# Operand chunks of 1280 bytes, tokens at byte 64 of 256, and weight slabs moved by 192 bytes

## The chip, the cores and the metric

The kernel runs on one core of a Trainium2 chip. The metric is the device time of one execution in microseconds (us); lower is better. The core has five engines with their own instruction streams: TensorE (PE, with its weight loads listed apart as PEld), VectorE (DVE), ScalarE (ACT), GpSimd (POOL) and SyncE (SP, which here only issues transfers). All matrix products read their two operands from SBUF, 128 partitions of on-chip memory, and add into PSUM.

## The reference

Three layers over 16 meta tokens and 256 tokens of width 1024, all in float32. Cut to what matters:

```python
h = concat([meta_tokens, x])                       # 272 tokens (the padding to 384 is never seen)
# block 1
proj = rmsnorm(h, norm1) @ w_in                    # pool, forgetting and stick-breaking attention inputs
h = h + concat([y_pool, y_fox, y_sb]) @ w_out
a = rmsnorm(h, norm2)
h = h + (silu(a @ w_gate) * (a @ w_up)) @ w_down   # width 2816
h = rmsnorm(h, final_norm)[NMETA:]                 # 256 tokens from here on
# block 2, two layers: mixer_ab (convolution, attention), then mixer_c (gated recurrence)
x = x + mixer(rmsnorm(x, mix_norm))
x = x + square(relu(rmsnorm(x, mlp_norm) @ w_up)) @ w_down   # width 4096
return rmsnorm(x, final_norm_2)
```

## The kernel before

The activations lie transposed: a chunk is 128 channels (partitions) by 256 or 272 tokens, and the model width is KC = 8 chunks. The weights come as 275 slabs of 512 KB, each [128, 8, 128], in the order of use, through a ring of R = 4 buffers. For each slab SP loads `raw`, ACT rounds it into `whi` (L513), and DVE writes the rest, raw - whi, into `wlo` (L929). The activations are split in the same way, into `ahi` and `alo` (normed inputs of a product, 8 chunks) or `hidhi` and `hidlo` (hidden activations of an MLP, two chunks in turn). A product in float32 is then three matmuls of the rounded type: whi by hi, whi by lo, wlo by hi. The helper `three` (its lines are L1363, L1364 and L1365) issues them in this order, each with a weight load of 128 x 128.

A slab is used in one of two ways. `column` makes one chunk of the output: 8 times `three`, chunk k of the slab by chunk k of `ahi` and `alo`. `row` adds into all 8 output chunks: 8 times `three`, chunk j of the slab always by the same moving operand, which is one chunk of `hidhi`/`hidlo` (`hidden_row`) or of `ahi`/`alo` (`operand_row`, the three output projections OUT1, OUT2 and OUT3). `first_columns` makes the first two columns of a stage together, in an order of its own (L1391 and L1397). So a slab is 24 matmuls. The MLP loops take columns and rows in turn; in MLP1 two columns (gate and up) go with one row.

The stages in order of time: IN1 with the attention of block 1 and OUT1; MLP1; IN2 with convolution and attention, and OUT2; MLP2; IN3 and OUT3; MLP3. The moving operand has 256 columns of 4 bytes, except in 16 slabs of IN1, which take all 272 tokens.

Where the operands lie. The allocator places the buffers one behind the other in the order of the `sb(...)` calls, at multiples of 32 bytes; the first, `raw`, begins at byte 16,512 of each partition, which is 128 past a multiple of 256. `raw`, `whi` and `wlo` take 16,384 bytes each, so every slab, and every 512-byte chunk of weights in it, begins at byte 128 of 256. `ahi` and `alo` also begin at byte 128 of 256; their chunks are T1 = 272 elements, or 1088 bytes, which is 64 past a multiple of 256, and the 256 tokens of a chunk begin 64 bytes into it. So the moving operand of chunk k begins at byte 192, 0, 64, 128 (of 256) for k = 0, 1, 2, 3, and again for k = 4 to 7. `hidhi` and `hidlo` begin at byte 64, their chunks are 1024 bytes, and so all of them begin at 64. `tri_r` and `ones_r`, the weights of some sums in the stick-breaking attention (L1571 to L1574), begin at 64. `sq`, the squares for the norms, begins at 128, so the tokens of its chunks 0, 2, 4 and 6 begin at 192 and 64 in turn.

Of the kernel before, what the change touches and what calls it, by code (L numbers as in the profile page):

```python
# [25 lines left out]
F32 = mybir.dt.float32  # L26
F32R = mybir.dt.float32r
ALU = mybir.AluOpType
ACT = mybir.ActivationFunctionType
AX = mybir.AxisListType.X  # L30

P = 128
DM = 1024
KC = DM // P
SEQ = 256
NMETA = 16
T1 = NMETA + SEQ
EPS = 1e-6
BIG = 1.0e30

# [143 lines left out]
def build(nc, slabs, xT, par_in, fbias_in, poolw_in, gatew_in, convw_in, out):  # L184
    with ExitStack() as ctx:
        def sb(name, shape, dt=F32):
            return ctx.enter_context(nc.sbuf_tensor(name, shape, dt))
# [4 lines left out]
        bank = [ctx.enter_context(nc.psum_tensor(f"bank{i}", [P, 512], F32)) for i in range(8)]  # L192
# [16 lines left out]
        def in1_bank(i):  # L209
            return acc_bank[0] if i == 3 else col_bank(i)  # L210

        raw = sb("raw", [P, R, KC, P])
        whi = sb("whi", [P, R, KC, P], F32R)
        wlo = sb("wlo", [P, R, KC, P], F32R)
        h = sb("h", [P, KC, T1])
        af = sb("af", [P, KC, SEQ])
        ahi = sb("ahi", [P, KC, T1], F32R)
        alo = sb("alo", [P, KC, T1], F32R)
        sq = sb("sq", [P, KC, T1])
        gg, half_gb = sb("gg", [P, KC]), sb("half_gb", [P, 2 * CONV_C])  # L220
        std = sb("std", [P, T1])
        rstd = sb("rstd", [P, T1])
        r1, ln_r = sb("r1", [P, SEQ]), sb("ln_r", [P, SEQ])
        proj = sb("proj", [P, 20, T1])
        hidhi = sb("hidhi", [P, 4, SEQ], F32R)
        hidlo = sb("hidlo", [P, 4, SEQ], F32R)
        tri_r = sb("tri_r", [P, P], F32R)
        ones_r = sb("ones_r", [P, P], F32R)
        par = sb("par", [P, PAR_N + KC])
# [66 lines left out]
        af_ready, ahi_ready, alo_ready = sem("af_ready"), sem("ahi_ready"), sem("alo_ready")  # L296
# [42 lines left out]
        def row_operand(s, k):  # L339

            if s == A_LRU and k < 2:
                return hidhi[:, k, :], hidlo[:, k, :]
            return ahi[:, k, NMETA:], alo[:, k, NMETA:]

        block = ctx.enter_context(nc.Block())

# [147 lines left out]
        def _(act):  # L494
# [40 lines left out]
            def residual_hi(i, lo=NMETA):  # L535

                for k in range(KC):
                    act.wait_ge(h_ready, KC * (i - 1) + k + 1)
                    if i < N_FINAL:
                        g = GAIN[i] + k  # L540
                        act.activation(ahi[:, k, lo:], h[:, k, lo:], ACT.Copy, scale=par[:, g:g + 1]).then_inc(ahi_ready, 1)
                        for j in (SQUARES_CHUNKS if i in (N_MIX0, N_MIXC) else SQUARES_ROWS).get(k, ()):
                            residual_squares(i, j)
                    else:
                        act.activation(sq[:, k, lo:], h[:, k, lo:], ACT.Square).then_inc(sq_ready, 1)  # L545
# [72 lines left out]
            for i in range(PIECES):  # L618
                act.wait_ge(x_loaded[i], 16)
                for k in (2 * i, 2 * i + 1):  # L620
                    g = GAIN[N_NORM1] + k
                    act.activation(ahi[:, k, :], h[:, k, :], ACT.Copy, scale=par[:, g:g + 1]).then_inc(ahi_ready, 1)
                for b in range(2):
                    act.wait_ge(piece_loaded[b][i], 16)
                    act.activation(whi[:, b, 2 * i:2 * i + 2, :], raw[:, b, 2 * i:2 * i + 2, :], ACT.Copy)\
                       .then_inc(hi_done if i == PIECES - 1 else piece_hi, 1)
# [123 lines left out]
            for i in range(len(IN2_FIRST)):  # L750
                split_ahead(IN2 + i)
                if i in (1, 3, 5, 7):
                    k = GLU_ORDER[i // 2]
# [6 lines left out]
            n = IN2 + len(IN2_FIRST)  # L760
# [109 lines left out]
            for i in range(2 * KC):  # L870
                if IN3 + i < OUT3 - 1:
                    split_ahead(IN3 + i)
                if i < KC:
                    w, b = COL["c_conv_w_2"] + KC * (LRU_T - 1) + i, COL["c_conv_b_2"] + i
# [35 lines left out]
            for k in range(FINAL_D, KC):  # L910
                g = GAIN[N_FINAL] + k
# [5 lines left out]
        def _(dve):  # L917
# [31 lines left out]
            def residual_lo(i, s, k, lo=NMETA):  # L949

                g = GAIN[i] + k
                dve.wait_ge(ahi_ready, KC * s + k + 1)
                dve.scalar_tensor_tensor(alo[:, k, lo:], h[:, k, lo:], par[:, g:g + 1], ahi[:, k, lo:].bitcast(F32),  # L953
                                         ALU.mult, ALU.subtract).then_inc(alo_ready, 1)

            def acc_add(m, n, i, s):
# [58 lines left out]
            for i in range(PIECES):  # L1015
                for b in range(2):
# [4 lines left out]
                    w = (slice(None), b, slice(2 * i, 2 * i + 2), slice(None))  # L1021
# [37 lines left out]
            for u in range(ROW1_SLOT + KC):  # L1059
                n = IN1 + FOX_READY + u  # L1060
# [7 lines left out]
                if u in SB_SCORES:  # L1068
# [4 lines left out]
                    for hd in range(2):  # L1073
                        ins = dve.tensor_tensor(sbz[p % 2][:, hd, :], sb_bank[hd][:, 0:SBW], sbneg[:, :], ALU.add)
# [7 lines left out]
                if u in SB_SUMS:  # L1082
                    p = SB_SUMS[u]
                    dve.wait_ge(r_ready, p + 1)
                    for a, c0, c1 in ((0, 0, SEQ), (1, SEQ, SBW)):
                        w = sbz[p % 2][:, :, c0:c1]
                        ins = dve.tensor_tensor(w, w, sum_bank[a], ALU.subtract)
                    ins.then_inc(r_masked, 1)
                if u == 6:

                    dve.wait_ge(pool_d, 1)
                    for w, buf, p0, c in ((2, win, 0, 0), (4, win2, HD, 0), (8, win, 0, 1), (16, win2, HD, 1)):
                        ins = dve.scalar_tensor_tensor(pd[p0:p0 + HD, c, :], buf[p0:p0 + HD, c, NMETA:], 1.0 / w,
                                                       proj[p0:p0 + HD, PU + c, NMETA:], ALU.mult, ALU.subtract)
                    ins.then_inc(pool_d, 1)
                if u == 7:
                    dve.wait_ge(pool_mixed, 1)
                    for c in range(2):
                        g = COL["pool_scale"] + c
# [93 lines left out]
            n = IN2 + len(IN2_FIRST)  # L1193
# [112 lines left out]
            for i, c in enumerate(IN3_ORDER):  # L1306
# [9 lines left out]
                if 1 <= i <= KC:  # L1316

                    k = i - 1
                    dve.wait_ge(tap0, k + 1)
                    for t in range(LRU_T - 1):  # L1320
                        w = COL["c_conv_w_2"] + KC * t + k
                        x0 = NMETA - LRU_T + 1 + t
                        ins = dve.scalar_tensor_tensor(af[:, k, :], proj[:, 8 + k, x0:x0 + SEQ], par[:, w:w + 1],
                                                       af[:, k, :], ALU.mult, ALU.add)
# [21 lines left out]
            for k in range(FINAL_D):  # L1346
                g = GAIN[N_FINAL] + k
                ins = dve.tensor_scalar(af[:, k, :], h[:, k, NMETA:], par[:, g:g + 1], None, ALU.mult)
# [10 lines left out]
        def _(pe):  # L1359
            def three(dst, n, j, xh, xl, start=False, stop=False):  # L1360

                hi, lo = whi[:, n % R, j, :], wlo[:, n % R, j, :]
                pe.matmul(dst, hi, xh, start=start, stop=False, skip_group_check=True)  # L1363
                pe.matmul(dst, hi, xl, start=False, stop=False, skip_group_check=True)  # L1364
                return pe.matmul(dst, lo, xh, start=False, stop=stop, skip_group_check=True)  # L1365
# [4 lines left out]
            def column(n, bank, q=0, lo=NMETA):  # L1370

                slab_ready(n, q)
                for k in range(KC):
                    ins = three(bank[:, lo:T1], n, k, ahi[:, k, lo:], alo[:, k, lo:], k == 0, k == KC - 1)
                ins.then_inc(slab_used, 1)

            def first_columns(n, s, lo=NMETA):

                if n > IN1:
                    slab_ready(n + 1)  # L1380
                for k in range(KC):
                    if n == IN1 and k % 2 == 0:
                        if k < KC - 2:
                            pe.wait_ge(piece_lo, k + 2)
                        else:
                            slab_ready(n + 1)
                    pe.wait_ge(ahi_ready, KC * s + k + 1)
                    for b in range(2):
                        dst, slot = gemm_bank[b][:, lo:T1], (n + b) % R
                        for w in (whi, wlo):  # L1390
                            pe.matmul(dst, w[:, slot, k, :], ahi[:, k, lo:], start=(k == 0 and w is whi), stop=False,  # L1391
                                      skip_group_check=True)
                for k in range(KC):
                    pe.wait_ge(alo_ready, KC * s + k + 1)
                    for b in range(2):
                        dst, slot = gemm_bank[b][:, lo:T1], (n + b) % R
                        ins = pe.matmul(dst, whi[:, slot, k, :], alo[:, k, lo:], start=False, stop=(k == KC - 1),  # L1397
                                        skip_group_check=True)
                        if k == KC - 1:
                            ins.then_inc(slab_used, 1)  # L1400
# [114 lines left out]
            for t in range(2):  # L1515
                ins = pe.transpose(aux_bank[:, FOX_HEADS * t:FOX_HEADS * t + FOX_HEADS],
                                   cum[0:FOX_HEADS, NMETA + P * t:NMETA + P * t + P],
                                   ident[0:FOX_HEADS, 0:FOX_HEADS])
# [78 lines left out]
            for u in range(ROW1_SLOT + KC):  # L1597
# [13 lines left out]
                if u == 7:  # L1611
# [3 lines left out]
                    for g in range(4):  # L1615
                        b, c = HD * (g % 2), g // 2
                        ins = pe.matmul(aux_bank[b:b + HD, SEQ * c:SEQ * c + SEQ], poolw[b:b + HD, c, :],
                                        pd[b:b + HD, c, :], start=True, stop=True)
# [32 lines left out]
                if 1 <= u < ROW1_SLOT:  # L1651
                    n = IN1 + FOX_READY + u
# [44 lines left out]
            n, taken = IN2 + len(IN2_FIRST), E_IN2 + len(IN2_FIRST)  # L1697
# [20 lines left out]
            for u in range(MOBA_U + 3):  # L1718
# [18 lines left out]
                if new_pair:  # L1737
                    pe.wait_ge(gemm_evac, taken)
                    for g in range(2):
                        ins = pe.transpose(acc_bank[2][:, P * g:P * g + P],  # L1740
                                           proj[:, 16 + u // 4, NMETA + P * g:NMETA + P * g + P], ident[:, :])
                    ins.then_inc(vT, 1)
                if u in IN2_STEP:
# [3 lines left out]
                    n, taken = n + 1, taken + 1  # L1747
# [44 lines left out]
            for i in range(2, 2 * KC):  # L1792
# [3 lines left out]
                for k in GATES.get(i, ()):  # L1796
# [5 lines left out]
                    for g in range(2):  # L1802
                        ins = pe.matmul(half(acc_bank[k % 4], g), gatew[:, g, k, :], af[:, k, :], start=True, stop=True)  # L1803
# [81 lines left out]
```

## Time and profile before

| | us |
|---|---|
| median of 3 runs (886.36 to 1056.22) | 887.29 |
| the profiled execution | 886.04 |
| its span on the core | 884.3 |
| outside its span | 1.7 |
| PE busy in the span | 868.6 (98%) |
| PEld busy in the span | 837.4 (95%) |
| DVE / ACT / POOL busy | 607.5 / 470.6 / 95.0 |
| granted TensorE clock, mean | 0.998 |

The 1056.22 us is one run of three. The share of busy time of PE says only that some matmul is always under way: matmuls are pipelined, and the profile models their ends, so a listed duration (some 280 ns) is far longer than the time that a matmul adds. What a matmul adds is the distance between the starts of two that follow each other, and that is read from the order of time.

### The profile page before, as it was taken

What the parts mean: (1) busy time and instruction counts of PE and PEld (TensorE: products, weight loads), DVE (VectorE), ACT (ScalarE), POOL (GpSimd) and SP (SyncE); (2) the same over time, 40 slices, a digit from 0 to 9 for tenths busy, and PEclk for the clock granted to TensorE, in tenths of its full rate; (3) what the DMA queues carried; (4) which work ended last, traced back from release to release, by engine and by line L of the source; (5) the groups of instructions that cost most, each with busy time, mean ns of one, the idle gap of its engine ahead of it and who ended that gap; (6) DMA issues with size and microseconds to landing.
All of it is one profiled execution on the core that took longest, in us unless ns stands there. A gap on an engine that the chain in (4) does not pass through costs nothing.

```text
span 884.3 us, 19363 instructions
## 1 busy us (share of the span) xinstructions
PE 868.6 (98%) x7310; PEld 837.4 (95%) x7310; DVE 607.5 (69%) x994; ACT 470.6 (53%) x755; POOL 95.0 (11%) x139
## 2 busy tenths in 40 slices
PE   8999999999999999999999999999999999999996
PEld 8888899999999999787999999999999999999996
DVE  4766558666566587877866666668979966666665
ACT  6556666434444385448744444445786644444443
POOL 3420002000000029611100000001110100000001
PEclk9999999999999999999999999999999999999999
DMA  7532336665655648623465555555534565555551
GB/s 250 170 118 97 118 122 223 204 191 173 204 177 181 198 147 234 175 98 125 160 225 189 183 187 187 189 188 166 166 131 158 169 214 189 189 188 185 188 174 48
DMA packets 44434, 152.10 MB, mean 172 GB/s; under 512 B 5604, under 2 KB 6884, under 8 KB 44388
## 3 DMA queue, kind: packets, MB, share of 16 engines
q1 hardware_dynamic: 41184, 145.52, 50.3%
q0 software_dynamic: 2400, 4.89, 1.8%
q10 hardware_dynamic: 804, 1.04, 0.3%
q8 instruction: 33, 0.54, 0.3%
q14 instruction: 13, 0.11, 0.0%
HBM read 148.64 MB, written 1.05 MB: 169 GB/s over the span
## 4 chain that ended last, share of the span: by engine, by line
PE 87%; DVE 7%; ACT 3%; issue 1%; DMA 1%; SPq 0%; DVEq 0%; ACTq 0%
PE bank L1363 26%; PE bank L1365 26%; PE bank L1364 26%; DVE alo L953 2%; DVE wlo L929 2%; PE bank L1713 1%; PE bank L1397 1%; PE bank L1447 1%; PE bank L1492 1%; PE bank L1469 1%; PE bank L1803 1%; ACT whi L513 1%; DMA raw<-in_slabs 1%; DVE h L963 1%; PE bank L1391 1%
## 5 line engine op out<-in xcount | busy, mean ns | idle before, releaser
L1363 PE MATMUL bank<-ahi,whi 128*128 128x256 f32 (+1 forms) x1400 | 400.4, 286 | 1.9 <-DVE alo L947 1.2
L1364 PE MATMUL bank<-alo,whi 128*128 128x256 f32 (+1 forms) x1400 | 394.0, 281 | 0.0
L1365 PE MATMUL bank<-ahi,wlo 128*128 128x256 f32 (+1 forms) x1400 | 393.9, 281 | 0.0
L929 DVE TENSOR_TENSOR wlo<-raw,whi 128x1024 fp32r<-128x1024 f32 x273 | 332.2, 1225 | 30.3 <-ACT whi L513 30.2
L513 ACT ACTIVATE whi<-raw 128x1024 fp32r<-128x1024 f32 x273 | 282.4, 1051 | 93.1 <-PE bank L1365 83.4
L1363 PEld LDWEIGHTS bank<-ahi,whi 128*128 128x128 f32 x1400 | 264.0, 189 | 6.4 <-DVE alo L947 2.6
L1364 PEld LDWEIGHTS bank<-alo,whi 128*128 128x128 f32 x1400 | 264.0, 189 | 0.4
L1365 PEld LDWEIGHTS bank<-ahi,wlo 128*128 128x128 f32 x1400 | 264.3, 189 | 0.0
L1363 PE MATMUL bank<-hidhi,whi 128*128 128x256 f32 x704 | 195.1, 277 | 0.7 <-DVE hidlo L947 0.7
L1365 PE MATMUL bank<-hidhi,wlo 128*128 128x256 f32 x704 | 195.1, 277 | 0.0
L1364 PE MATMUL bank<-hidlo,whi 128*128 128x256 f32 x704 | 194.4, 276 | 0.0
L1363 PEld LDWEIGHTS bank<-hidhi,whi 128*128 128x128 f32 x704 | 132.3, 188 | 0.9 <-DVE hidlo L947 0.9
L1364 PEld LDWEIGHTS bank<-hidlo,whi 128*128 128x128 f32 x704 | 132.2, 188 | 0.0
L1365 PEld LDWEIGHTS bank<-hidhi,wlo 128*128 128x128 f32 x704 | 132.1, 188 | 0.0
L1249 DVE SCALAR_TENSOR_TENSOR y<-bank,rstd 128x256 f32<-128x256 f32 x64 | 27.3, 426 | 119.4 <-PE bank L1365 117.4
L834 ACT ACTIVATE hidhi<-y 128x256 fp32r<-128x256 f32 x64 | 26.8, 419 | 133.1 <-DVE y L1249 130.1
L390 POOL TENSOR_TENSOR sq<-sq 128x256 f32<-128x256 f32 (+1 forms) x19 | 17.1, 912 | 320.6 <-ACT sq L545 173.9
L395 POOL TENSOR_TENSOR sq<-sq 128x256 f32<-128x256 f32 x12 | 9.9, 831 | 356.0 <-ACT sq L531 179.9
L972 DVE SCALAR_TENSOR_TENSOR proj<-bank,rstd 128x256 f32<-128x256 f32 (+1 forms) x56 | 23.7, 425 | 33.9 <-PE bank L1365 33.3
L724 ACT ACTIVATE hidhi<-y 128x256 fp32r<-128x256 f32 x22 | 9.2, 418 | 58.8 <-DVE y L1132 58.8
L953 DVE SCALAR_TENSOR_TENSOR alo<-h,par,ahi 128x256 fp32r<-128x256 f32 (+1 forms) x48 | 29.2, 672 | 0.0
L1257 DVE TENSOR_TENSOR hidlo<-y,hidhi 128x256 fp32r<-128x256 f32 x64 | 27.2, 425 | 2.3
(223 smaller groups left out, 724.4 us busy)
## 6 DMA issues: line engine op xcount, KB each, us to landing
raw<-in_slabs SPq DMA_DIRECT2D x273, 512.0 KB, 3.5
shared<-in_convw POOLq DMA_DIRECT2D x4, 512.0 KB, 6.8
shared<-zpad POOLq DMA_DIRECT2D x48, 35.5 KB, 3.6
raw<-in_slabs SPq DMA_DIRECT2D x8, 128.0 KB, 5.4
vtok<-in_gatew POOLq DMA_DIRECT2D x2, 512.0 KB, 5.4
out<-y SPq DMA_DIRECT2D x4, 256.0 KB, 2.8
h<-in_xT ACTq DMA_DIRECT2D x3, 272.0 KB, 5.2
h<-in_xT SPq DMA_DIRECT2D x1, 272.0 KB, 3.5
```

The costliest lines, as they stand in the source:

```text
L390: pool.tensor_tensor(a, a, sq[:, 2 * j + 1, lo:], ALU.add).then_inc(sum_ready, 1)
L395: ins = pool.tensor_tensor(sq[:, a, NMETA:], sq[:, a, NMETA:], sq[:, b, NMETA:], ALU.add)
L513: act.activation(whi[:, n % R, :, :], raw[:, n % R, :, :], ACT.Copy).then_inc(hi_done, 1)
L834: act.activation(hidhi[:, hid_buf(f, FF2 - 1), :], hid[:, f % 2, :], ACT.Square).then_inc(hid_hi, 1)
L929: dve.tensor_tensor(wlo[:, n % R, :, :], raw[:, n % R, :, :], whi[:, n % R, :, :].bitcast(F32), ALU.subtract).then_inc(lo_done, 1)
L953: dve.scalar_tensor_tensor(alo[:, k, lo:], h[:, k, lo:], par[:, g:g + 1], ahi[:, k, lo:].bitcast(F32), ALU.mult, ALU.subtract).then_inc(al ...
L972: dve.scalar_tensor_tensor(proj[:, d, lo:], src[:, lo:T1], scale, rstd[:, lo:], ALU.mult, ALU.mult).then_inc(gemm_evac, 1)
L1249: dve.scalar_tensor_tensor(hid[:, f % 2, :], col_bank(f)[:, NMETA:T1], 0.0, rstd[:, NMETA:], ALU.max, ALU.mult).then_inc(gemm_evac, 1)
L1257: dve.tensor_tensor(hidlo[:, b, :], hid2[:, f % 2, :], hidhi[:, b, :].bitcast(F32), ALU.subtract).then_inc(hid_lo, 1)
L1363: pe.matmul(dst, hi, xh, start=start, stop=False, skip_group_check=True)
L1364: pe.matmul(dst, hi, xl, start=False, stop=False, skip_group_check=True)
L1365: return pe.matmul(dst, lo, xh, start=False, stop=stop, skip_group_check=True)
```

## The change

`ahi` and `alo` get chunks of STRIDE_A = 320 elements (1280 bytes) in place of 272; the products read the same 256 or 272 elements of each, so a few open slices get their end written out. Three unused buffers are placed ahead of others and move what follows them: 192 bytes ahead of `raw`, 192 ahead of `ahi`, 128 ahead of `hidhi`. No instruction is added or removed, and none changes its shape or its place in the order.

Worked out from the sizes, the places after are: `raw`, `whi`, `wlo` and their chunks at byte 64 of 256 (before 128); the tokens of every chunk of `ahi` and `alo` at 64 (before 192, 0, 64, 128 in turn), and the whole chunk of 272 at 0; `hidhi` and `hidlo` at 64 as before, and so everything behind them; `sq` at 0 (before 128), so the tokens of its chunks 0, 2, 4 and 6 at 64 and 192 in turn. The last buffer ends 3584 bytes higher, inside the memory.

```diff
+STRIDE_A, PAD_W, PAD_A, PAD_H = 320, 48, 48, 32
...
+        sb("pad_w", [P, PAD_W])
         raw = sb("raw", [P, R, KC, P])
         whi = sb("whi", [P, R, KC, P], F32R)
         wlo = sb("wlo", [P, R, KC, P], F32R)
         h = sb("h", [P, KC, T1])
         af = sb("af", [P, KC, SEQ])
-        ahi = sb("ahi", [P, KC, T1], F32R)
-        alo = sb("alo", [P, KC, T1], F32R)
+        sb("pad_a", [P, PAD_A])
+        ahi = sb("ahi", [P, KC, STRIDE_A], F32R)
+        alo = sb("alo", [P, KC, STRIDE_A], F32R)
...
         proj = sb("proj", [P, 20, T1])
+        sb("pad_hid", [P, PAD_H])
         hidhi = sb("hidhi", [P, 4, SEQ], F32R)
         hidlo = sb("hidlo", [P, 4, SEQ], F32R)
...
-            return ahi[:, k, NMETA:], alo[:, k, NMETA:]
+            return ahi[:, k, NMETA:T1], alo[:, k, NMETA:T1]
...
-                    ins = three(bank[:, lo:T1], n, k, ahi[:, k, lo:], alo[:, k, lo:], k == 0, k == KC - 1)
+                    ins = three(bank[:, lo:T1], n, k, ahi[:, k, lo:T1], alo[:, k, lo:T1], k == 0, k == KC - 1)
...
```

The lines left out put the same `T1` at the end of the slices in `residual_hi`, in the first loop of ACT, in `residual_lo` and in `first_columns`.

## Rows read from the trace of the kernel before

**Rows 1.** The page: the span, busy time by engine, and the last chain by engine.
```profile
span 884.3 us, 19363 instructions
...
PE 868.6 (98%) x7310; PEld 837.4 (95%) x7310; DVE 607.5 (69%) x994; ACT 470.6 (53%) x755; POOL 95.0 (11%) x139
...
PE 87%; DVE 7%; ACT 3%; issue 1%; DMA 1%; SPq 0%; DVEq 0%; ACTq 0%
```

**Rows 2.** Windows by stage (us from:to, length, busy and count by engine): IN1, MLP1.
```profile
0.00:141.00 141.00, 136.90 (x1072) 123.82 (x1073) 91.62 (x170) 87.40 (x181) 28.75 (x42) 1.00 0.42 141
141.00:323.00 182.00, 182.00 (x1553) 181.82 (x1553) 116.05 (x163) 86.48 (x122) 2.08 (x5) 1.00 0.63 202
```

**Rows 3.** Groups by line and shape: count, busy us, mean ns, idle before and releaser.
```profile
L1363 PE MATMUL bank<-ahi,whi 128*128 128x256 f32 x1288 | 366.8, 285 | 1.9 <-DVE alo L947 1.2 <-DVE wlo L929 0.7
...
L929 DVE TENSOR_TENSOR wlo<-raw,whi 128x1024 fp32r<-128x1024 f32 x273 | 332.2, 1225 | 30.3 <-ACT whi L513 30.2
...
L1363 PE MATMUL bank<-hidhi,whi 128*128 128x256 f32 x704 | 195.1, 277 | 0.7 <-DVE hidlo L947 0.7
...
L1363 PE MATMUL bank<-ahi,whi 128*128 128x272 f32 x112 | 33.6, 300 | 0.0
...
L1391 PE MATMUL bank<-ahi,whi 128*128 128x256 f32 x80 | 19.8, 287 | 0.4
```

**Rows 4.** Timeline of PE (start us, duration): a column, a row (its 7th matmul too), the next column, MLP2.
```profile
499.87 0.28 PE L1363 MATMUL bank<-ahi,whi 128*128 128x256 f32 x1
...
502.70 0.28 PE L1363 MATMUL bank<-hidhi,whi 128*128 128x256 f32 x1
...
503.41 0.28 PE L1363 MATMUL bank<-hidhi,whi 128*128 128x256 f32 x1
...
505.45 0.28 PE L1363 MATMUL bank<-ahi,whi 128*128 128x256 f32 x1
```

**Rows 5.** Timeline of PE: OUT1, chunk 2; the second is 18 matmuls after the first.
```profile
115.86 0.28 PE L1365 MATMUL bank<-ahi,wlo 128*128 128x256 f32 x1
...
117.90 0.28 PE L1365 MATMUL bank<-ahi,wlo 128*128 128x256 f32 x1
```

**Rows 6.** Timeline of PE: OUT1, chunk 3; the second is 17 matmuls after the first.
```profile
119.16 0.28 PE L1363 MATMUL bank<-ahi,whi 128*128 128x256 f32 x1
...
121.20 0.28 PE L1365 MATMUL bank<-ahi,wlo 128*128 128x256 f32 x1
```

**Rows 7.** Timeline of PE: OUT1, chunk 0; the second is 21 matmuls after the first.
```profile
105.09 0.28 PE L1365 MATMUL bank<-ahi,wlo 128*128 128x256 f32 x1
...
107.56 0.28 PE L1365 MATMUL bank<-ahi,wlo 128*128 128x256 f32 x1
```

**Rows 8.** Timeline of PE: OUT1, chunk 1; the second is 20 matmuls after the first.
```profile
110.38 0.28 PE L1363 MATMUL bank<-ahi,whi 128*128 128x256 f32 x1
...
112.75 0.28 PE L1365 MATMUL bank<-ahi,wlo 128*128 128x256 f32 x1
```

**Rows 9.** Timeline of PEld: the first three weight loads of chunk 2's slab in OUT1.
```profile
115.16 0.19 PEld L1363 LDWEIGHTS bank<-ahi,whi 128*128 128x128 f32 x1
115.27 0.19 PEld L1364 LDWEIGHTS bank<-alo,whi 128*128 128x128 f32 x1
115.40 0.19 PEld L1365 LDWEIGHTS bank<-ahi,wlo 128*128 128x128 f32 x1
```

**Rows 10.** Timeline of PE: 288 columns, stick-breaking attention; the second is 2 matmuls after the first.
```profile
98.48 0.30 PE L1572 MATMUL bank<-hidlo,ones_r 128*128 128x288 f32 x1
...
98.75 0.29 PE L1574 MATMUL bank<-hidlo,tri_r 128*128 128x288 f32 x1
```

**Rows 11.** Timeline of PE: a slab of 272 columns in IN1; the second is 22 matmuls after the first.
```profile
20.60 0.28 PE L1364 MATMUL bank<-alo,whi 128*128 128x272 f32 x1
...
23.37 0.29 PE L1365 MATMUL bank<-ahi,wlo 128*128 128x272 f32 x1
```

**Rows 12.** The chain in order of time (start, us): the norm's sums ahead of MLP1.
```profile
140.76 1.73 PE bank L1447 x8
```

More of the change, by code:

```diff
@@ L540, in residual_hi @@
                         g = GAIN[i] + k
-                        act.activation(ahi[:, k, lo:], h[:, k, lo:], ACT.Copy, scale=par[:, g:g + 1]).then_inc(ahi_ready, 1)
+                        act.activation(ahi[:, k, lo:T1], h[:, k, lo:], ACT.Copy, scale=par[:, g:g + 1]).then_inc(ahi_ready, 1)
                         for j in (SQUARES_CHUNKS if i in (N_MIX0, N_MIXC) else SQUARES_ROWS).get(k, ()):
@@ L621, in _ @@
                     g = GAIN[N_NORM1] + k
-                    act.activation(ahi[:, k, :], h[:, k, :], ACT.Copy, scale=par[:, g:g + 1]).then_inc(ahi_ready, 1)
+                    act.activation(ahi[:, k, 0:T1], h[:, k, :], ACT.Copy, scale=par[:, g:g + 1]).then_inc(ahi_ready, 1)
                 for b in range(2):
@@ L952, in residual_lo @@
                 dve.wait_ge(ahi_ready, KC * s + k + 1)
-                dve.scalar_tensor_tensor(alo[:, k, lo:], h[:, k, lo:], par[:, g:g + 1], ahi[:, k, lo:].bitcast(F32),
+                dve.scalar_tensor_tensor(alo[:, k, lo:T1], h[:, k, lo:], par[:, g:g + 1], ahi[:, k, lo:T1].bitcast(F32),
                                          ALU.mult, ALU.subtract).then_inc(alo_ready, 1)
@@ L1390, in first_columns @@
                         for w in (whi, wlo):
-                            pe.matmul(dst, w[:, slot, k, :], ahi[:, k, lo:], start=(k == 0 and w is whi), stop=False,
+                            pe.matmul(dst, w[:, slot, k, :], ahi[:, k, lo:T1], start=(k == 0 and w is whi), stop=False,
                                       skip_group_check=True)
@@ L1396, in first_columns @@
                         dst, slot = gemm_bank[b][:, lo:T1], (n + b) % R
-                        ins = pe.matmul(dst, whi[:, slot, k, :], alo[:, k, lo:], start=False, stop=(k == KC - 1),
+                        ins = pe.matmul(dst, whi[:, slot, k, :], alo[:, k, lo:T1], start=False, stop=(k == KC - 1),
                                         skip_group_check=True)
```

## The prediction, made before the change was timed

> **What bounds the kernel now.** I read the page first: PE is busy 98% of the span of 884.3 us, and the chain that ended last is 87% PE [rows 1]. The windows by stage say where that holds without a gap: MLP1 (141 to 323 us) is 182.00 us of 182.00 on PE, at a granted clock of 1.00 (the level of 2.4 GHz), and MLP2 (436 to 614) is the same; in IN1 to OUT1 PE stands still for 4 of 141 us [rows 2]. The groups by line give the counts and show that PE is not kept waiting: L1363 on `ahi` has 1.9 us of idle time ahead of 1288 matmuls, L1363 on `hidhi` 0.7 ahead of 704 [rows 3]. The splits of DVE have slack (L929: 332.2 us). So in the MLPs the time is the number of matmuls times the distance between their starts, and only that distance can be changed by moving operands.
>
> The distance has to be read in the order of time, since the listed durations overlap. In MLP2 a column, which goes through all 8 chunks of `ahi`, takes 2.83 us for 24 matmuls, 117.9 ns each; a row on `hidhi` takes 2.75, 114.6 each [rows 4]. At 2.4 GHz, 256 columns at one per clock would be 106.7. Why do two kinds of slab with the same shapes differ? The three output projections tell it, since a row there has one chunk of `ahi` as its moving operand throughout. I take the stretches in which the distance has settled:
>
> - chunk 2 (tokens at byte 64, weights at 128): 2.04 us for 18, 113.3 ns [rows 5]
> - chunk 3 (tokens at 128, weights at 128): 2.04 for 17, 120.0 [rows 6]
> - chunk 0 (tokens at 192): 2.47 for 21, 117.6 [rows 7]
> - chunk 1 (tokens at 0): 2.37 for 20, 118.5 [rows 8]
>
> Same weights' place, same engine, same shape: the place of the moving operand alone makes 113 or 120. The rows on `hidhi`, at 64, settle at the 113.3 of chunk 2: the last 18 of the row take 2.04 us. Their first matmuls behind a column are longer, which makes the 114.6 [rows 4].
>
> **What the place works against.** This decides the sign, as the change moves both operands. The weight loads answer. At the start of a slab, after a wait, the first weight load has no matmul streaming beside it, and the second starts 0.11 us later; the third, loaded while a matmul streams, starts 0.13 after that [rows 9]. So the load alone needs some 110 ns and the matmul 107, and both are held up when they run side by side. My reading: two streams out of the same memory get into each other's way, as if the bytes of a partition were served in four places of 64 bytes in turn. Then not the moving operand's place counts, but its distance from the weights': tokens minus weights is -64 in the good case, 0 in the worst (120.0), +64 and +128 between. It fits that the worst case is the one where both begin at the same place.
>
> The change puts both at 64. By distance that is 0, chunk 3's case, for every column and every row, and the rows on `hidhi`, whose tokens stay where they are, lose the good case because the weights move away under them.
>
> One place of the trace already has weights at 64: the sums with `tri_r` and `ones_r`, with moving operands of two pieces of 144 that begin at 64 and at 192. From 98.48 to 98.75 us two matmuls take 135 ns each, with some 5 ns of rounding [rows 10]. The 32 columns over 256 are 13 ns at 2.4 GHz, so the good case would be 127 there and the worst 133. Half of the operand is at another place, so this is weak evidence, but it leans to the worst case.
>
> **The change part by part**, against the profiled execution of 886.04 us (its span 884.3 and 1.7 around it; the median of the runs shown, 887.29, is 0.14% above).
>
> 1. Rows on `hidhi`/`hidlo`: 704 x 3 = 2112 matmuls [rows 3], from 114.6 to 120.0 [rows 4, 6]: 2112 x 5.4 = +11.4 us. All but 48 lie in the MLPs, where nothing hides it.
> 2. Columns of the MLPs: 102 slabs of 24 and three pairs of first columns of 48 make 2592, from 117.9 to 120.0: +5.4 us.
> 3. The other matmuls of 256 columns on `ahi`: 3 x 1288 on L1363 to L1365 and 240 on L1391 and L1397 are 4104 [rows 3], less 2592 leaves 1512, from 117.4 (the mean of the four chunks) to 120.0: +3.9. They lie in stages where PE also waits for splits and softmaxes, so part of a slower PE falls into those waits. Bounds 0 and 3.9; I take half, +2.0.
> 4. The 384 matmuls of 272 columns in IN1 now begin at 0 with weights at 64, distance -64, the good case. Before they go through all four, 2.77 us for 22, 125.9 [rows 11]. The nearest gain is that of a column going to the good case, 117.9 to 113.3: -4.6 x 384 = -1.8; with the waits of IN1, bounds 0 and -1.8, I take -0.9.
> 5. `sq` moves by 128. The four chunks that the float32 sums read begin at 192 and 64 in turn before, and at 64 and 192 after; their 8 entries take 1.73 us, 216 each, near the 213 of two passes of 256 columns at 2.4 GHz [rows 12]. The same two places in another order: nothing. Bounded by 7 ns, the good case against the worst, for some 60 entries: 0.4 us either way, and PE itself would show it.
> 6. The longer stride of `ahi`: ACT and DVE write and read one chunk per instruction, so their shapes are the same. The loads of slabs land at 64 in place of 128; a slab is split 3 slabs ahead of its use, and the one idle entry of L1363 that names a split is 0.7 us [rows 3]. Nothing, hidden by PE's own time; were that cover gone, the wait would be seen as idle time on L1363.
>
> Sum: 11.4 + 5.4 + 2.0 - 0.9 = +17.9, so 886.04 + 17.9 = 903.9, **904 us**, 2.0% above before. Bounds of this case: without part 3 and with all of -1.8, +15 or 901; some of the 114.6 was only rounding and transitions, so 898 below. Above, 3.9 and no gain on part 4 make 907; and if both at 64 behaved as in the sums with `tri_r` (135 less 13, 122), 6216 x 2 = 12.4 more, 916 at the far end. Own range 898 to 910.
>
> **The rivals.**
>
> *The tokens' own place counts, and the weights' does not.* For it: within this trace every slab has its weights at 128, so tokens at 64 and a distance of -64 are the same rows. Then columns settle at 113.3 like chunk 2: part 2 becomes 2592 x -4.6 = -11.9, part 3 1512 x -4.1 = -6.2 or half of it, the longer starts of rows vanish (2112 x -1.3 = -2.7), part 4 stays. Sum -18.6 to -21.7: 864 to 867, **866**, 2.3% faster. It decides if a steady row on `hidhi` stays at 113.3 when the weights are at 64. Against it: a lone stream would have no reason to like 64 and dislike 0, and the loads of rows 9 show that the other stream matters. The Trainium skill speaks for this rival: "TensorE: Matmul & The Clock Gate", Part 2 (Step-by-step), has two independent SBUF read ports, so that loading the next weights does not take read bandwidth from the running matmul; by it moving the weights costs nothing and the sum is 866. The trace does not bear it out at the start of a slab, where the load next to a stream starts its successor 0.13 us on and the lone one 0.11 [rows 9].
>
> *Weights at 64 break the pattern, and the case is a middling one.* If the places are served in an order other than a plain turn, both at 64 may be like chunk 0 or 1, 117.6 or 118.5. Then `hidhi` pays 2112 x 3.5 = 7.4 and `ahi` nothing: **893**, within 2%. Against it: the pattern repeats exactly after four steps of 64, which fits a plain turn.
>
> *Both at 64 take away the conflict.* The spacing falls to the lone load's 110 [rows 9]: 2112 x 4.6 + 4104 x 7.7 = 41 us, **845**. Against it: rows 10, and the one case with equal places that is shown, which is the worst.
>
> **How the numbers follow.** The forecast gets 0.68, the tokens' own place 0.16, the middling case 0.11, no conflict 0.05. A change of about 2% is what a measurement of this kernel can tell from none; that is 904 to 905, right where the forecast lies, and what is uncertain there is how much of parts 1 and 3 is absorbed. So its 0.68 splits into 0.38 slower and 0.30 same; with the middling case same is 0.41, and the two faster cases are 0.21. The range leaves out the case without conflict and the far upper end: 862 to 911.
>
> **What would show it.** Right: in MLP2 a column and a row take 2.88 us each (24 x 120.0), the first matmuls of a row no longer differ from the rest, all rows of OUT1 look like chunk 3's, and the matmuls of 272 columns get closer together. Wrong: rows on `hidhi` still at 113.3 (the tokens' own place), or at 117 to 119 (middling), or below 113. Wrong in part 3: idle time of PE in IN1 and IN2 that shrinks by more than the half I took. If DVE or ACT groups change their mean, the move of buffers cost them something that I put at nothing.

## The result, and the profile after

The changed kernel takes 902.73 us (median of 4 runs, 902.56 to 902.94) against 886.83 before: ratio 1.0184, 95% interval 1.0171 to 1.0197. It is slower by 1.8%. The ratio is taken over runs in the fast state, which leaves out the 1056.22 us of the kernel before. The profiled execution took 902.94 us, 16.9 more than that of before (886.04), and its span grew by the same 16.9, from 884.3 to 901.2.

The page of the kernel after: span, busy time by engine, and the last chain by engine; compare [rows 1].

```profile
span 901.2 us, 19363 instructions
...
PE 885.5 (98%) x7310; PEld 855.5 (95%) x7310; DVE 606.9 (67%) x994; ACT 470.1 (52%) x755; POOL 95.0 (11%) x139
...
PE 92%; DVE 4%; ACT 3%; issue 1%; DMA 1%; SPq 0%; DVEq 0%; ACTq 0%
```

The counts of instructions are the same, DVE and ACT are as busy as before, and PE has 16.9 us more: everything that was lost was lost on PE. The windows from 460 to 590 us, inside MLP2, of the kernel before and then of the kernel after (stretch, length, busy and count of PE, PEld, DVE, ACT and POOL, granted clock, share of the DMA engines, GB/s):

```profile
460.00:590.00 130.00, 130.00 (x1121) 130.00 (x1120) 81.07 (x118) 56.72 (x71) 0.00 (x0) 1.00 0.57 187
460.00:590.00 130.00, 130.00 (x1086) 130.00 (x1085) 77.80 (x113) 54.70 (x68) 0.00 (x0) 1.00 0.55 182
```

PE is busy throughout at the same granted clock of 1.00, and gets 35 matmuls fewer done. The timeline of PE, a row and a column of MLP2 in the kernel after (start, duration); compare [rows 4]:

```profile
498.51 0.28 PE L1370 MATMUL bank<-hidhi,whi 128*128 128x256 f32 x1
...
501.39 0.28 PE L1370 MATMUL bank<-ahi,whi 128*128 128x256 f32 x1
...
504.27 0.28 PE L1370 MATMUL bank<-hidhi,whi 128*128 128x256 f32 x1
```

Row and column take 2.88 us each, 24 x 120.0 ns; before it was 2.75 and 2.83. The row of chunk 2 in OUT1, where [rows 5] had 113.3, in the same timeline of the kernel after:

```profile
115.60 0.28 PE L1370 MATMUL bank<-ahi,whi 128*128 128x256 f32 x1
...
117.64 0.28 PE L1372 MATMUL bank<-ahi,wlo 128*128 128x256 f32 x1
```

That is 2.04 us for 17, 120.0: chunk 2 now looks like chunk 3 did [rows 6]. Its tokens begin at byte 64 as before, its weights no longer at 128 but at 64. The matmuls of 272 columns came closer together; the same slab as in [rows 11], 21 in 2.60 us, 123.8 against 125.9:

```profile
20.71 0.29 PE L1371 MATMUL bank<-alo,whi 128*128 128x272 f32 x1
...
23.31 0.28 PE L1371 MATMUL bank<-alo,whi 128*128 128x272 f32 x1
```

By stage, from the first matmul on L1363 (L1370 after) of one stage to that of the next, in the timelines of PE (so the first pair of columns of a stage, on lines of its own, counts to the stage ahead):

| stage | before, us | after, us | difference |
|---|---|---|---|
| IN1 and OUT1 | 142.1 | 141.9 | -0.2 |
| MLP1 | 187.5 | 192.1 | +4.6 |
| IN2 and OUT2 | 111.6 | 112.5 | +0.9 |
| MLP2 | 180.7 | 186.5 | +5.8 |
| IN3 and OUT3 | 80.1 | 80.2 | +0.1 |
| MLP3 | 182.3 | 188.0 | +5.7 |

The three MLPs carry 16.1 of the 16.9, and the other stages together 0.8. The windows of the kernel after, IN1 and MLP1 (compare [rows 2]):

```profile
0.00:141.90 141.90, 137.44 (x1077) 124.15 (x1078) 92.60 (x171) 88.11 (x181) 29.76 (x44) 1.00 0.42 141
141.90:334.00 192.10, 191.80 (x1590) 191.06 (x1588) 121.27 (x171) 91.02 (x130) 4.85 (x7) 1.00 0.59 191
```

IN2 and OUT2, then IN3 and OUT3, in the kernel before:

```profile
329.60:441.20 111.60, 108.57 (x992) 96.23 (x991) 89.55 (x180) 68.54 (x133) 43.62 (x68) 1.00 0.51 158
621.90:702.00 80.10, 79.13 (x619) 76.13 (x617) 71.67 (x121) 60.75 (x97) 9.37 (x12) 1.00 0.48 158
```

and the same in the kernel after:

```profile
334.00:446.50 112.50, 109.65 (x993) 97.51 (x991) 89.56 (x180) 68.58 (x133) 43.87 (x68) 1.00 0.51 157
633.00:713.20 80.20, 79.38 (x618) 77.12 (x617) 71.51 (x121) 60.65 (x97) 9.50 (x12) 1.00 0.48 158
```

The idle time of PE, length less busy, went from 4.1 to 4.5 us in IN1 and OUT1, from 3.0 to 2.9 in IN2 and OUT2, and from 1.0 to 0.8 in IN3 and OUT3. So little of the slower matmuls shows as idle time taken up; a wait shorter than the 280 ns that a matmul is listed with does not show in these numbers.

### The profile page after: what moved, and what is told of

Same layout as the page of the kernel before. It is cut to its first block, busy times and chain, and to the rows that moved or that the text cites. A ratio compares the mean times of both kernels' runs of the same rounds, so it can differ in the third digit from the quotient of the medians.

```text
span 901.2 us, 19363 instructions
## 1 busy us (share of the span) xinstructions
PE 885.5 (98%) x7310; PEld 855.5 (95%) x7310; DVE 606.9 (67%) x994; ACT 470.1 (52%) x755; POOL 95.0 (11%) x139
## 4 chain that ended last, share of the span: by engine, by line
PE 92%; DVE 4%; ACT 3%; issue 1%; DMA 1%; SPq 0%; DVEq 0%; ACTq 0%
PE bank L1370 27%; PE bank L1372 27%; PE bank L1371 27%; PE bank L1404 1%; PE bank L1398 1%; PE bank L1720 1%; DVE alo L960 1%; PE bank L1454 1%; PE bank L1499 1%; PE bank L1476 1%; PE bank L1810 1%; DVE wlo L936 1%; DMA raw<-in_slabs 1%; ACT whi L520 1%; PE bank L1539 0%
## 5 line engine op out<-in xcount | busy, mean ns | idle before, releaser
L1370 PE MATMUL bank<-ahi,whi 128*128 128x256 f32 (+1 forms) x1400 | 403.2, 288 | 1.8 <-DVE alo L954 1.1
L936 DVE TENSOR_TENSOR wlo<-raw,whi 128x1024 fp32r<-128x1024 f32 x273 | 332.0, 1224 | 30.8 <-ACT whi L520 30.8
L520 ACT ACTIVATE whi<-raw 128x1024 fp32r<-128x1024 f32 x273 | 282.1, 1050 | 101.8 <-PE bank L1372 92.3
L1370 PEld LDWEIGHTS bank<-ahi,whi 128*128 128x128 f32 x1400 | 268.0, 191 | 5.6 <-issue 2.2
L1371 PEld LDWEIGHTS bank<-alo,whi 128*128 128x128 f32 x1400 | 268.1, 192 | 0.4
L1372 PEld LDWEIGHTS bank<-ahi,wlo 128*128 128x128 f32 x1400 | 268.0, 191 | 0.0
L1370 PE MATMUL bank<-hidhi,whi 128*128 128x256 f32 x704 | 199.3, 283 | 0.5 <-DVE hidlo L954 0.5
L1371 PE MATMUL bank<-hidlo,whi 128*128 128x256 f32 x704 | 199.2, 283 | 0.0
L1372 PE MATMUL bank<-hidhi,wlo 128*128 128x256 f32 x704 | 199.2, 283 | 0.0
L1370 PEld LDWEIGHTS bank<-hidhi,whi 128*128 128x128 f32 x704 | 135.2, 192 | 0.7 <-DVE hidlo L954 0.7
L1372 PEld LDWEIGHTS bank<-hidhi,wlo 128*128 128x128 f32 x704 | 135.2, 192 | 0.0
L1371 PEld LDWEIGHTS bank<-hidlo,whi 128*128 128x128 f32 x704 | 135.2, 192 | 0.0
```

The costliest lines, as they stand in the source:

```text
L520: act.activation(whi[:, n % R, :, :], raw[:, n % R, :, :], ACT.Copy).then_inc(hi_done, 1)
L936: dve.tensor_tensor(wlo[:, n % R, :, :], raw[:, n % R, :, :], whi[:, n % R, :, :].bitcast(F32), ALU.subtract).then_inc(lo_done, 1)
```

## The experiments

The theory to be tested is that the distance tokens minus weights (in bytes, within 256) sets the spacing of the matmuls. The rivals are that the tokens' own place counts, or the weights' own. For the settled spacing in a run I use one window of 130 us inside MLP2, all of it matmuls of 256 columns, and divide by its count less 2.4 (that many under way at the edges count too; 1086 in the kernel after then give 130 / 1083.6 = 120.0, and 1121 before give 116.2, the mean of columns and rows).

**e1: the weights alone back at 128** (tokens all at 64, distance -64).

```diff
-STRIDE_A, PAD_W, PAD_A, PAD_H = 320, 48, 48, 32
+STRIDE_A, PAD_W, PAD_A, PAD_H = 320, 64, 32, 32
```

> The changed kernel with the weights alone taken back from byte 64 to byte 128 of 256 (tokens stay at 64 for every chunk of ahi, alo, hidhi and hidlo). Distance theory (what counts is tokens minus weights): -64 everywhere, so every matmul of 256 columns settles at 113.3 ns in place of 120.0; in the MLPs that is 4704 x 6.7 = 31 us less, and 0 to 3 more elsewhere: 868 to 872 us against 902.7. Theory that the weights at 64 are a bad place by themselves: the same here. Theory that the tokens' place alone counts: 120.0 as in the changed kernel, 903 us.

Measured: 884.14 us, the median of ten times, against 886.11 before: 0.2% less. The sign is that of the distance theory, and the tokens' own place falls as the cause, but the size is missed by 12 to 16 us. The ten times lie in groups: 877.1 to 879.8 (four), 884.0 to 884.7 (three), 890.5 to 890.7 (three), steps of some 6.5 us. The granted clock is 0.995 to 0.999 in all ten, so the clock does not make the groups. The windows of the profiled execution (877.09 us), inside MLP2 and MLP3, show what does:

```profile
460.00:590.00 130.00, 130.00 (x1149) 1.00 0.58 193
720.00:850.00 130.00, 130.00 (x1106) 1.00 0.56 186
```

1149 matmuls are 113.4 ns each, 1106 are 117.8. Two MLPs of one execution, with the same instructions at the same places, settle at different spacings and keep them to their end. An MLP has some 1500 matmuls; 1500 x 4.4 ns = 6.6 us, near the step between the groups. One, two or all three MLPs at the longer spacing would make the three groups; only an execution of the lowest was profiled, so for the other two this is not shown. MLP1 of this execution changed its spacing once. Timeline of PE, the column ahead of the first row, that row, and the column behind it; from each line to the next are the 24 matmuls of one slab:

```profile
144.47 0.28 PE L1370 MATMUL bank<-ahi,whi 128*128 128x256 f32 x1
147.29 0.28 PE L1370 MATMUL bank<-hidhi,whi 128*128 128x256 f32 x1
150.03 0.28 PE L1370 MATMUL bank<-ahi,whi 128*128 128x256 f32 x1
152.75 0.28 PE L1370 MATMUL bank<-ahi,whi 128*128 128x256 f32 x1
```

The column takes 2.82 us (117.5 each), the row 2.74 and the column behind it 2.72 (113.3), and 113.3 it stays. The change falls on the start of the row: its first step is 0.13 us, some 5 ns longer than those ahead of it, and there is no other gap; all chunks are at the same distance. Both spacings show in OUT1 too, a few microseconds apart. Timeline of PE in this run, chunk 1 (the first two lines, 20 matmuls apart) and chunk 2 (17 apart):

```profile
109.91 0.28 PE L1370 MATMUL bank<-ahi,whi 128*128 128x256 f32 x1
...
112.27 0.28 PE L1372 MATMUL bank<-ahi,wlo 128*128 128x256 f32 x1
...
115.48 0.28 PE L1370 MATMUL bank<-ahi,whi 128*128 128x256 f32 x1
...
117.41 0.28 PE L1372 MATMUL bank<-ahi,wlo 128*128 128x256 f32 x1
```

2.36 us for 20 is 118.0, 1.93 for 17 is 113.5, at the same distance.

**e2: the weights alone moved to 64**, all else as before.

```diff
+        sb("pad_w", [P, 48])
         raw = sb("raw", [P, R, KC, P])
         whi = sb("whi", [P, R, KC, P], F32R)
         wlo = sb("wlo", [P, R, KC, P], F32R)
+        sb("pad_h", [P, 16])
         h = sb("h", [P, KC, T1])
```

> The kernel before with raw, whi and wlo alone moved to byte 64; all else at its old place. Distance theory: rows on hidhi go to 120.0 (+12 us), and the chunks of ahi change their parts: in the output projections chunk 0 (tokens at 192, distance 128) 118.5, chunk 1 (at 0, -64) 113.3, chunk 2 (at 64, 0) 120.0, chunk 3 (at 128, +64) 117.6; columns, a mix, stay near 118; 898 to 900 us. Theory that weights at 64 are bad by themselves: chunk 1 does not get the 113.3, every chunk is at 118 or more, 903 or more. Theory that only the tokens' place counts: 886.8, no change.

Measured: 898.21 us in one run, against 886.11 before: +12.1 us for the place of the slabs alone. A row on `hidhi` in MLP2, from its first matmul to that of the next column in the timeline of PE, takes 2.88 us in place of 2.75, 120.0 each:

```profile
501.90 0.29 PE L1365 MATMUL bank<-hidhi,whi 128*128 128x256 f32 x1
...
504.78 0.28 PE L1365 MATMUL bank<-ahi,whi 128*128 128x256 f32 x1
```

Timeline of PE in OUT1, chunk 2 (17 matmuls between the first two lines) and chunk 3 (20 between the last two):

```profile
116.11 0.28 PE L1365 MATMUL bank<-ahi,whi 128*128 128x256 f32 x1
...
118.15 0.28 PE L1367 MATMUL bank<-ahi,wlo 128*128 128x256 f32 x1
...
119.05 0.28 PE L1365 MATMUL bank<-ahi,whi 128*128 128x256 f32 x1
...
121.41 0.28 PE L1367 MATMUL bank<-ahi,wlo 128*128 128x256 f32 x1
```

Chunk 2, the best of before, is at 120.0; chunk 3, the worst of before, is at 118.0, as +64 was. Chunk 0, at distance 128, took 118.5. The classes moved with the weights, as the distance theory said, with one miss: chunk 1, at -64, took 118.0 (20 in 2.36 us) and not 113.3, the slower of the two spacings that e1 shows for -64. Chunk 5, whose tokens begin at the same place of 256 bytes as those of chunk 1, took the faster one in the same OUT1, 1.93 us for 17, 113.5:

```profile
126.76 0.28 PE L1365 MATMUL bank<-ahi,whi 128*128 128x256 f32 x1
...
128.69 0.28 PE L1367 MATMUL bank<-ahi,wlo 128*128 128x256 f32 x1
```

`raw` moves along with `whi` and `wlo` in e1 and e2, and ACT and DVE read and write at these places as well, so the runs alone do not say that PE's own weight loads are the second stream. The trace of the kernel after does by elimination: between 460 and 590 us every start on PE follows the last by 120 ns, whether ACT and DVE are at work or not (they are busy for 54.70 and 77.80 of the 130 us). Of what the profile lists, only the weight loads come with every matmul (x1085 by x1086); the transfers, a 0.55 share of the DMA engines there, follow the slabs.

**e3: the same distance elsewhere**, tokens at 192, weights at 0.

```diff
-STRIDE_A, PAD_W, PAD_A, PAD_H = 320, 48, 48, 32
+STRIDE_A, PAD_W, PAD_A, PAD_H = 320, 32, 32, 32
...
         hidlo = sb("hidlo", [P, 4, SEQ], F32R)
+        sb("pad_tri", [P, 32])
```

> Another pair of places with the distance -64: tokens of all chunks at byte 192, weights at byte 0. Distance theory: 113.3 ns for every matmul of 256 columns, the time of the run with weights back at 128 within 0.3%, 868 to 872 us. Own places (tokens at 64 good, at 192 worse by 4.3 ns, as the kernel before has it): 117.6 and 890 or more.

Measured: 891.77 us, 20 us more than the distance theory expected. Its window in MLP2:

```profile
460.00:590.00 130.00, 130.00 (x1107) 1.00 0.55 185
```

117.7 in this window, and 117.8 in the other two MLPs: all three at the longer spacing, which is the highest group of e1. But in OUT1 the rows of chunks 0, 1 and 2 settled at 113.4. Timeline of PE, chunk 2, 17 matmuls apart:

```profile
115.38 0.28 PE L1371 MATMUL bank<-ahi,whi 128*128 128x256 f32 x1
...
117.31 0.28 PE L1373 MATMUL bank<-ahi,wlo 128*128 128x256 f32 x1
```

That is 1.93 us, 113.5. So the fast spacing is not bound to tokens at 64 or weights at 128; the time by itself would have misled.

**e4: wlo alone at 64**, whi at 128, tokens at 64.

```diff
-STRIDE_A, PAD_W, PAD_A, PAD_H = 320, 48, 48, 32
+STRIDE_A, PAD_W, PAD_A, PAD_H = 320, 64, 48, 32
...
+        sb("pad_lo", [P, 48])
         wlo = sb("wlo", [P, R, KC, P], F32R)
```

> Tokens at 64, whi at 128, wlo alone at 64: one weight load in three has the distance 0. Distance theory with the conflict between a running matmul and the load of the next weights: in each group of three, the matmul on alo or hidlo (whi by lo, during which wlo is loaded) takes about 120 or more and the other two 113.3, a mean near 115.6; 878 to 882 us. Rival: what counts is the place of the weights that the matmul itself uses; then the third of a group (wlo by hi) takes 120 and the second 113.3, at the same total.

Measured: 892.32 us, 1106 matmuls in the window, 117.8 for all three of a group. Both versions of the expectation missed: the mean of 115.6 did not come, and no matmul of a group is at the 120.0 of distance 0, though one weight load in three has it. So a rule by which each matmul pays for its own pair of places does not hold as it stands, and which matmul pays is not answered. One row of OUT1 (chunk 2) stayed in a third pattern, near 122 on average. Inconclusive.

**e5: a push in each column.** If which spacing a stretch falls into is decided at its start, something that recurs could bring it back. In the kernel before, every column ends in chunk 7 at distance 0, and the rows behind it settled at 113.3 [rows 4]. So from e1, chunk 7 alone is put 64 bytes further:

```diff
+def own(t, k, lo):
+    o = 16 if k == KC - 1 else 0
+    return t[:, k, lo + o:T1 + o]
...
-                    ins = three(bank[:, lo:T1], n, k, ahi[:, k, lo:T1], alo[:, k, lo:T1], k == 0, k == KC - 1)
+                    ins = three(bank[:, lo:T1], n, k, own(ahi, k, lo), own(alo, k, lo), k == 0, k == KC - 1)
...
```

(The other accesses to a chunk of `ahi` and `alo` go through `own` as well.)

> Weights at 128 and tokens at 64 as in the run with weights back at 128, but the tokens of chunk 7 of ahi and alo lie 64 bytes further, at 128 (distance 0). In that run the same distance -64 settled at 113.3 ns in MLP1 and MLP2 and at 117.8 in all of MLP3, and the times lay in steps of 6.6 us. Theory of two settled states: which one a stretch without a wait falls into is decided at its first matmuls and then kept, until something pushes it; in the kernel before each column ends in a chunk of distance 0, and the row behind it was always at 113.3. Then three matmuls in 24 of a column are at 113 to 123, the rows and the rest of the columns at 113.3 in every execution: near 114.0 on average, 871 to 876 us, with a spread under 2 us. Rival: the state depends on something outside the order of matmuls (the memory's or the transfers' timing); then the rows keep either state and the times still lie 6 us and more apart.

Measured: 872.54 us (872.26 to 873.48), ratio to before 0.9847 (0.9831 to 0.9864): faster than both kernels, and without the groups of e1 in its 4 runs. Windows in MLP2 and MLP3:

```profile
460.00:590.00 130.00, 130.00 (x1145) 1.00 0.56 192
720.00:850.00 130.00, 130.00 (x1145) 1.00 0.55 189
```

113.8 in both, with the push paid. Timeline of PE, from the last chunk of a column into the row behind it:

```profile
496.32 0.28 PE L1377 MATMUL bank<-ahi,whi 128*128 128x256 f32 x1
496.44 0.27 PE L1378 MATMUL bank<-alo,whi 128*128 128x256 f32 x1
496.55 0.28 PE L1379 MATMUL bank<-ahi,wlo 128*128 128x256 f32 x1
496.67 0.28 PE L1377 MATMUL bank<-hidhi,whi 128*128 128x256 f32 x1
496.79 0.28 PE L1378 MATMUL bank<-hidlo,whi 128*128 128x256 f32 x1
496.90 0.28 PE L1379 MATMUL bank<-hidhi,wlo 128*128 128x256 f32 x1
...
499.40 0.28 PE L1377 MATMUL bank<-ahi,whi 128*128 128x256 f32 x1
```

The starts step by 0.12, 0.11, 0.12, 0.12, 0.11, and the rest of the row, 22 matmuls from 496.90 to 499.40, takes 2.50 us, 113.6.

**e6: distance +64** (weights at 0, tokens at 64).

```diff
-STRIDE_A, PAD_W, PAD_A, PAD_H = 320, 48, 48, 32
+STRIDE_A, PAD_W, PAD_A, PAD_H = 320, 32, 64, 32
```

> Tokens at 64, weights at 0: distance +64. Distance theory, from chunk 0 of the kernel before: 117.6 to 117.8 in every stretch, 890 to 892 us. If the states are not bound to the distance, some stretches show 113.3.

Measured: 891.46 us; 1106 in the window, 117.8 in all three MLPs. 11 slabs, all outside the MLPs, settled at 113.3, so +64 has the same two spacings as -64 and mostly takes the longer.

**e7 and e8: distances of half steps**, weights at 160 (-96; PAD_W 72, PAD_A 24) and at 96 (-32; PAD_W 56, PAD_A 40), else as e6.

> Tokens at 64, weights at 160: distance -96, half a step beyond the good one. If the memory is served in pieces of 64 bytes, the spacing lies between those of -64 (113.3 or 117.8) and -128 (118.5), 113 to 118.5, 870 to 896 us; if pieces are smaller than 32 bytes, there may be a spacing of its own, below 113.3 too (bound: the lone weight load's 110, 852 us).

> Tokens at 64, weights at 96: distance -32, half way between the changed kernel's 0 (120.0) and -64 (113.3 or 117.8). Distance theory: between 113.3 and 120.0, 870 to 903 us; a spacing that settles in one state only, below 117.8, would make it the better place.

Measured: 892.17 and 894.61 us. The windows in MLP2 of e7 and then of e8:

```profile
460.00:590.00 130.00, 130.00 (x1110) 1.00 0.54 186
```
```profile
460.00:590.00 130.00, 130.00 (x1101) 1.00 0.54 185
```

117.4 and 118.3: neither half step shows a spacing as low as 113.3 in any stage. e8 is at 118.3 in all three MLPs, so -32 showed one spacing alone, and it is no better place. -96 showed two, as -64 did: in MLP1 of e7 the matmuls are 118.7 apart, in MLP3 117.4 as in MLP2. The window in MLP1 of e7:

```profile
180.00:310.00 130.00, 130.00 (x1098) 130.00 (x1097) 78.98 (x106) 55.65 (x76) 0.00 (x0) 1.00 0.60 185
```

**e9 and e10: what the push needs.** e9 is e6 with chunk 7 at distance 0; e10 is e5 with chunk 7 at distance 128 (192 bytes further than the other chunks).

```diff
-    o = 16 if k == KC - 1 else 0
+    o = 48 if k == KC - 1 else 0
```

> Distance +64 (tokens at 64, weights at 0) with the tokens of chunk 7 at 0, distance 0: the mirror of the run with chunk 7 off by 64. With weights at 0 alone 11 of 244 slabs settled at 113.3 and the rest at 117.8. If a chunk of distance 0 always pushes what follows into the fast state, rows in the MLPs are at 113.3 and the time is 871 to 876 us. If the push works only where the tokens lie 64 behind the weights, rows stay at 117.8, with 120 in the chunks of distance 0: 891 to 893 us. In the kernel before, all settled rows at +64 were at 117.6 to 117.8, which speaks for the second.

> Distance -64 (tokens at 64, weights at 128) with the tokens of chunk 7 at 0, distance 128. If any change of place in a column brings the rows behind it to 113.3, the time is 872 to 877 us. If it takes the distance 0, rows keep whichever state they were in, 877 to 893 us, with 117.8 in some MLP; where the push leads into the slow state every time, 889 to 893.

Measured: 893.1 and 876.28 us. The windows in MLP2 of e9 and then of e10:

```profile
460.00:590.00 130.00, 130.00 (x1102) 1.00 0.54 184
```
```profile
460.00:590.00 130.00, 130.00 (x1138) 1.00 0.56 190
```

At +64 the push does nothing but cost (118.2). At -64 a push from distance 128 works like one from 0 and costs a little more (114.5 against 113.8). It does not work at once each time: in MLP1 of e10 the first row, behind two columns with a push, and the column after it still settled at 117.8. So, by one run each, it does not take the distance 0; it takes a change of place, and tokens 64 behind the weights.

## Why the prediction was right, and where it was not

The time, 902.73, lies 1.3 us from the 904 that were predicted. At 1.8% it is under the 2% where the prediction drew its line between slower and same; it had given that side 0.30 of the forecast's 0.68. By the steps:

- *What bounds the kernel* held. PE took all of the 16.9 us; DVE and ACT groups kept their means (the split into `wlo` 1224 ns against 1225, [rows 3]; that into `whi` 1050 against 1051).
- *The distance counts, not a place of its own* held for the case that decides here: at distance 0 everything settles at 120.0, at two different pairs of places (128 and 128 before, 64 and 64 after and in e2). e2 shows it with nothing but the slabs moved. As a rule that each distance has one spacing it was wrong: at -64 and at +64 there are two, 113.3 and 117.8. The rows of before, in the output projections and on `hidhi`, had one at each and hid this. The forecast was spared by luck: the change leads to distance 0, which showed one spacing in every run, and the same rule put e1 12 to 16 us and e3 20 us too low.
- *Part 1*, +11.4 for the rows, and *part 2*, +5.4 for the MLP columns: 16.8 together (16.5 without the 48 rows' matmuls outside the MLPs), measured 16.1 over the MLPs. Each was off, in opposite ways. The 114.6 and 117.9 were read from one row and one column with starts in steps of 10 ns; over the rows and columns of the MLPs the timelines of before give 114.2 and, for nearly every column, 118.3. So a row's matmul lost 5.8 ns and not 5.4, a column's 1.7 and not 2.1, and the two nearly cancel in the sum.
- *Parts 3 and 4*, +2.0 and -0.9: +1.1 predicted, +0.8 measured over the other stages. The 272-column matmuls gained 2.1 ns each and not 4.6 (2.6 over the settled ends of their slabs), so part 4 was mis-sized: -0.8 to -1.0 before waits, where the bound was -1.8. In part 3 the columns were taken at 117.4, the mean of the four chunks; outside the MLPs the slabs of 256 columns on `ahi` settled at 117.77 on average before and 119.95 after, 2.2 ns and not 2.6, which makes 3.3 us and not 3.9. That part of this fell into waits is argued from the 0.8 that is left; the idle time of PE shrank by 0.3 us from IN2 to OUT3 and grew in IN1, far less than the half that was taken, so the waits are not shown to have absorbed it.
- *Parts 5 and 6* at nothing held: the norm's sums (`sq`, 256 columns) are 7.7 us for 32 entries before and after, and the writes of `ahi` and `alo` take 498 and 701 ns against 497 and 707.

Of the rivals, *the tokens' own place* falls: rows on `hidhi`, whose tokens were not moved, went from 113.3 to 120.0. Against it, for this kernel, stands e2, where only the slabs moved and the time grew by 12.1 us. The Trainium skill says in "TensorE: Matmul & The Clock Gate", Part 2 (Step-by-step), that loading the next tile's weights takes no read bandwidth from the running matmul; e2 does not agree, as the matmuls' spacing went with the place of the weights, from 113.3 to 120.0 on `hidhi`. *The middling case* falls for both at 64, and so does *no conflict*. In none of the runs did a matmul of 256 columns settle below 113.3. The Trainium skill, on the same page, Part 2 (Back-to-back issue gap), gives columns / 2.4 + 2.5 ns for the isolated gap, an estimate of 109.2 ns for 256; no run here shows it next to a load of float32 weights.

That the memory serves a partition in turns of 64 bytes stays a reading: it explained the sign and the best and worst distance, but it does not give the two spacings, it does not give e4, and the half steps did not single out a size of piece.

## What to carry to other kernels

When matmuls follow each other without a wait, read the distance between their starts by operand and by chunk: kinds of slabs with the same shape and different spacing point to where the operands lie. Keep the moving operand and the weights from beginning at the same place of 256 bytes; here that was the worst case, 120.0 against 113.3, and moving both to the "good" byte of one of them made every matmul of 256 columns the worst. Before trusting a single time for such a change, look whether the spacing is the same in all like stretches and repeat it: the plain fix, e1, lay anywhere from 877 to 891 us, and what made it both fast and steady (872.5) was one chunk per column out of step.

## What was not expected

Matmuls with identical operands can settle at either of two spacings and then keep it for the length of a stage. In e1, MLP2 stayed at 113.4 and MLP3 at 117.8 in one execution. Mostly a stretch kept the spacing of its first matmuls until a wait or a chunk at another place came; MLP1 of e1 changed with neither, at one start that came some 5 ns late (0.13 us, then 0.11). It is not symmetrical: with tokens 64 behind the weights a push led to 113.3 in the MLPs (e5, e10), with tokens 64 ahead it never did (e9, one run). What decides the spacing was not tried. Nor was the weight load moved apart from everything else: that it is the second stream rests on the even starts of the kernel after, and e4, which was to say which matmul pays, left that open.
